# Sums over partition groups: two fp32 products replaced by one bf16 product of three parts

### What is the reference?

```python
def rmsnorm(x, g):
    xf = x.astype(jnp.float32)
    y = xf * lax.rsqrt(jnp.mean(xf * xf, axis=-1, keepdims=True) + EPS)
    return (y * g.astype(jnp.float32)).astype(x.dtype)

for i in range(DEPTH):
    h = rmsnorm(x, pre_norm[i])
    m = even_layer(h, ...) if i % 2 == 0 else odd_layer(h, ...)
    x = x + rmsnorm(m, post_norm[i])
```

### What does the change do?

Each sum of squares is split on VectorE into three bf16 parts, which together hold nearly the fp32 value (EPS/4 is added to the rest, so that it comes out as EPS over the 4 partitions). TensorE multiplies the 24 columns of parts by a bf16 copy of blk in one product, and "var" adds the three parts of the result. ORDER stays as it is: VectorE's four new operations come at the step "ssum", and TensorE's product at that step waits for the last of them.

```diff
+        blkb = sb("blk_bf", [128, 128], BF16)
+        ssp = sb("ss_parts", [128, 2, 24], BF16)
+        ssr = sb("ss_rest", [128, 2, 8], F32)
...
                 elif kind == "ssum":
                     if k == NPE and j == 0:
-                        e.wait_ge(s_blk, 16)
-                    e.wait_ge(a_sq, nSq["sq", k, 2 * j + 1])
+                        e.wait_ge(d_blk, 1)
+                    e.wait_ge(d_p3, nSum1["var", k, j])
                     bank_free(s, "q")
-                    e.matmul(out=bank(s, "q")[:, 0:8], lhsT=blk, rhs=c_ss(k, 8 * j, 8 * j + 8), start=True,
+                    e.matmul(out=bank(s, "q")[:, 0:24], lhsT=blkb[:, :], rhs=ssp[:, j, :], start=True,
                              stop=True).then_inc(p_ss, 1)
...
                     e.wait_ge(p_ss, 2 * (k - NPE) + j + 1)
-                    e.tensor_scalar(out=c_var(k, lo, hi), in0=bank(("ssum", k, j), "q")[:, 0:8], scalar1=EPS,
-                                    scalar2=None, op0=ALU.add).then_inc(d_var, 1)
+                    e.tensor_reduce(out=c_var(k, lo, hi), in_=bank(("ssum", k, j), "q")[:, 0:24].rearrange(
+                        "p (t c) -> p c t", t=3), op=ALU.add, axis=mybir.AxisListType.X).then_inc(d_var, 1)
+                elif kind == "ssum":
+
+                    n = nSum1["var", k, j]
+                    ss, part = c_ss(k, 8 * j, 8 * j + 8), lambda t: ssp[:, j, 8 * t:8 * t + 8]
+                    if n == 1:
+                        e.wait_ge(s_blk, 16)
+                        e.tensor_copy(out=blkb[:, :], in_=blk).then_inc(d_blk, 1)
+                    if n > 2:
+                        e.wait_ge(p_ss, n - 2)
+                    e.wait_ge(a_sq, nSq["sq", k, 2 * j + 1])
+                    e.tensor_copy(out=part(0), in_=ss).then_inc(d_p0, 1)
+                    e.wait_ge(d_p0, n)
+                    e.scalar_tensor_tensor(out=ssr[:, j, :], in0=ss, scalar=EPS / 4, in1=part(0), op0=ALU.add,
+                                           op1=ALU.subtract).then_inc(d_p1, 1)
+                    e.wait_ge(d_p1, n)
+                    e.tensor_copy(out=part(1), in_=ssr[:, j, :]).then_inc(d_p2, 1)
+                    e.wait_ge(d_p2, n)
+                    e.tensor_tensor(out=part(2), in0=ssr[:, j, :], in1=part(1), op=ALU.subtract).then_inc(d_p3, 1)
```

More of the change, by code:

```diff
@@ L254, in build_nc @@
         d_var, d_xs, d_hT, d_halo, d_h, d_g, d_c1, d_c2, d_xh, d_sum, d_pool, d_edge, d_yb, d_bn, d_agg, \
-            d_lnv, d_nm, d_sv, d_uz, d_pv, d_to, d_pg, d_tr, d_gm = [
+            d_lnv, d_nm, d_sv, d_uz, d_pv, d_to, d_pg, d_tr, d_gm, d_blk, d_p0, d_p1, d_p2, d_p3 = [
                 sem(n) for n in ("dve_var", "dve_xs", "dve_hT", "dve_halo", "dve_h", "dve_g", "dve_c1", "dve_c2",
                                  "dve_xh", "dve_sum", "dve_pool", "dve_edge", "dve_yb", "dve_bn", "dve_agg",
-                                 "dve_lnv", "dve_nm", "dve_sv", "dve_uz", "dve_pv", "dve_to", "dve_pg", "dve_tr", "dve_gm")]
+                                 "dve_lnv", "dve_nm", "dve_sv", "dve_uz", "dve_pv", "dve_to", "dve_pg", "dve_tr", "dve_gm", "dve_blk", "dve_hi",
+                                 "dve_rest", "dve_mid", "dve_lo")]
         g_r, g_c0, g_ya, g_lr, g_yh, g_pr, g_add = [
```

### What does the profiler show before the change?

One profiled execution on the slowest core, in us unless ns is written; L12 is line 12 of the kernel. 1 busy time (PEld: TensorE's weight loads), 2 busy tenths in 40 slices (PEclk: granted clock), 3 DMA queues, 4 the chain that ended last, 5 costly groups with the idle time before them and its releaser, 6 DMA issues.

```text
span 939.0 us, 16128 instructions; the slowest of 8 cores (937.6 to 939.0 us)
## 1 busy us (share of the span) xinstructions
PE 921.6 (98%) x4670; PEld 435.8 (46%) x4670; DVE 588.0 (63%) x992; ACT 426.5 (45%) x1103; POOL 426.4 (45%) x376
## 2 busy tenths in 40 slices
PE   6999999999999999999999999999999999999997
PEld 3544444444444444444444444444444444444443
DVE  3576687968768786886845455463555644555435
ACT  4263554353463535445264354544545355353312
POOL 5333435544443444435536463543535535355342
PEclk9999999999999999999999999999999999999999
DMA  9999353395244243524979535244243333331142
GB/s 177 171 206 227 113 127 131 104 179 180 68 146 109 84 135 96 174 68 113 215 166 195 143 113 135 73 130 112 97 129 118 108 90 118 108 135 45 56 147 112
DMA packets 58294, 120.98 MB, mean 129 GB/s; under 512 B 6608, under 2 KB 35536, under 8 KB 58208
## 3 DMA queue, kind: packets, MB, share of 16 engines
q1 hardware_dynamic: 52880, 103.04, 36.5%
q0 software_dynamic: 5328, 16.91, 11.8%
HBM read 103.28 MB, written 33.55 MB: 146 GB/s over the span
## 4 chain that ended last, share of the span: by engine, by line
PE 91%; DMA 4%; issue 1%; ACT 1%; POOL 1%; DVE 1%; DVEq 0%; SPq 0%; POOLq 0%; ACTq 0%
PE psG L445 54%; PE psO L589 22%; PE psG L546 12%; DMA ring<-x 2%; DMA Win<-win 2%; PE psG L559 2%; PE psG L589 1%; POOL small L957 0%; ACT xs L617 0%; PE psG L523 0%; ACT xs L625 0%; DVE tmpw L800 0%; DVE hT L734 0%; ACT xs L633 0%; PE psG L568 0%
## 5 line engine op out<-in xcount | busy, mean ns | idle before, releaser
L445 PE MATMUL psG<-hT,Win 128*128 128x512 bf16 (+1 forms) x2592 | 569.8, 376 | 1.2 <-DMA Win<-win 1.0
L445 PEld LDWEIGHTS psG<-hT,Win 128*128 128x128 bf16 x2592 | 250.6, 98 | 285.1 <-issue 4.0
L993 POOL TENSOR_TENSOR ring<-ring,tmpo 128x1024 f32<-128x1024 f32 x60 | 147.9, 2466 | 83.7 <-DVE tmpo L922 83.6
L700 ACT ACTIVATE tmpo<-psO 128x1024 f32<-128x1024 f32 x60 | 61.3, 1021 | 123.6 <-PE psO L589 123.6
L589 PE MATMUL psO<-Wout,yT 128*128 128x512 bf16 x512 | 115.7, 379 | 0.0
L987 POOL TENSOR_TENSOR small<-small 128x1 f32<-128x1 f32 x64 | 42.9, 670 | 156.8 <-DVE small L898 154.0
L546 PE MATMUL psG<-Wv,hT 128*128 128x512 bf16 x512 | 113.1, 379 | 0.0
L625 ACT ACTIVATE xs<-ring,small 128x256 bf16<-128x256 f32 x224 | 93.5, 498 | 25.4 <-POOL small L957 25.4
L589 PE MATMUL psO<-Win,yT 128*128 128x512 bf16 x464 | 104.9, 379 | 0.0
L673 ACT ACTIVATE vbuf<-psG,small 128x512 bf16<-128x512 f32 x64 | 46.3, 773 | 118.9 <-DVE small L838 118.9
L982 POOL TENSOR_TENSOR yT<-tmpa,tmps 128x512 bf16<-128x512 f32 x64 | 80.7, 1270 | 32.9 <-DVE tmps L844 32.5
(11 more groups left out here) (87 smaller groups left out, 774.6 us busy)
## 6 DMA issues: line engine op xcount, KB each, us to landing
ring<-x SPq DMA_DIRECT2D x72, 512.0 KB, 5.9
ring<-x SPq DMA_DIRECT2D x224, 128.0 KB, 4.2
x<-ring SPq DMA_DIRECT2D x32, 512.0 KB, 3.3
out<-ring SPq DMA_DIRECT2D x31, 512.0 KB, 2.7
Win<-win POOLq DMA_DIRECT2D x8, 512.0 KB, 13.3
Win<-winz POOLq DMA_DIRECT2D x8, 512.0 KB, 13.1
Wout<-wout POOLq DMA_DIRECT2D x4, 512.0 KB, 24.8
Wv<-winv POOLq DMA_DIRECT2D x4, 512.0 KB, 13.3
```

The source lines that it names most:

```text
L445: i = e.matmul(out=dst, lhsT=Win[:, slot, dk, :], rhs=rhs[:, dk, :], start=(dk == 0), stop=(dk == 7))
L700: e.activation(out=tmpo[nOut[s] % 2][:, :], in_=pso(k, j), func=AF.Square, scale=RD, accum_out=c_pss(k, j)).then_inc(a_po, 1)
L993: e.tensor_tensor(out=x_in[:, :], in0=x_in[:, :], in1=tmpo[n % 2][:, :], op=ALU.add).then_inc(g_add, 1)
```

### How fast was the old version?

| what | value |
|---|---|
| median of 3 runs | 939.61 us |
| profiled execution: its own time, its span | 940.49 us, 939.0 us |
| TensorE, VectorE, ScalarE, GpSimd busy | 98%, 63%, 45%, 45% of the span |
| chain that ended last | PE 91%, DMA 4%, each other engine 1% or less |
| TensorE's granted clock, mean of a core | 0.996 to 0.999 |
| ssum on TensorE | 28 pairs of fp32 products, 128x8; no idle time before them |
| VectorE's "var" (L716) | 28 times, median 157 ns |

### What happened to the run time?

New time over old: 1.1833, so slower.

| | before | after |
|---|---|---|
| median | 939.54 us | 1111.85 us |
| profiled execution: its own time, its span | 940.49, 939.0 us | 1111.44, 1109.9 us |
| TensorE busy, and without work (span less busy) | 921.6, 17.4 us | 970.6, 139.3 us |
| granted clock, mean of a core | 0.996 to 0.999 | 0.941 to 0.948 |

The kernel is slower: the ratio is 1.1833, with a 95% interval of 1.1819 to 1.1847. The span grew by 170.9 us, of which 121.9 us is time in which TensorE does nothing and 49.0 us is time in which it is busy longer, with less work to do.

The account below looks back on a forecast made before the run. TensorE, busy 98% of the span, was taken as the bound. Distances of 73 us plus 29 us for the four operations made 102 us; less 3 and about 8, 939.6 + 91 gave about 1030 us, range 998 to 1050.

Parts of the forecast that it names:

- the main mechanism: At the 28 ssums TensorE's product newly waits for VectorE's four late operations; the wait goes straight into the end, 102 us.
- the small gain: At the 28 ssums, one bf16 product replaces two fp32 ones costing 4 us; 3 us were taken off.
- the backlog: VectorE's work left over from earlier steps, partly worked off while TensorE is held back; about 8 us taken off.
- The distances: How far VectorE came behind TensorE's product at each ssum: 4.6, 1.5 or 0.94 us, 73 us over 28.
- Step that failed first: TensorE around the ssums: 102 us of added waits were priced, with no term for slower products.
- Step that failed second: VectorE catches up while TensorE is held back, above all at the second ssum, 7.0 us behind before; about 8 us off.
- A term left out: VectorE's four operations per ssum were priced at about 0.15 us each, 29 us with hand-overs, with no term for hold-ups.

### Why was the prediction wrong?

The forecast was slower by about 90 us, to 1030 us; the change cost 172 us (939.5 to 1111.9 us), and the range of 998 to 1050 us did not hold it. The direction and the main mechanism were right; two steps of the sum failed, a term was left out of it, and the small gain did not come. Of the 82 us by which the forecast fell short, about 49 are slower products of TensorE, 18 held-up operations of VectorE, 8 the backlog and 3 the gain.

**The main cause, right.** The prediction held that a new wait goes straight into the end. TensorE has no idle time to give (it was busy for 98% of the span), and the change makes its small product wait for operations that VectorE does at its own place in its fixed order, where it is behind TensorE. TensorE now waits 28 times for the last operation of the split, 121.1 us in all. With a single VectorE copy ahead of the old fp32 products, and none of the split, the kernel took 1077.56 us, 138 us of the 172; with the whole split kept and only TensorE's product placed later in the list it took 978.79 us, 133 us less than the changed kernel. So it is above all the wait at this place that costs. The rest of the split with its product accounts for the other 34 us, and VectorE has room for the added work.

**The distances, right.** The forecast took each wait as the distance by which VectorE was behind before, 73 us in all, and about 1.05 us for the four operations. It held where nothing disturbed VectorE: 0.94 us became 2.02, and 4.64 us became 5.78 in most blocks, so 1.08 and 1.14 us more, and 28 x 1.08 is 30 us. From the start of the first operation to the product it is 1.24 us (290.53 to 291.77): the four start about 0.27 us apart, and the product 0.42 us after the last. The wait is shorter by the difference, as it is counted from the modelled end of the product before, 0.17 us after the point at which the next would have started. The estimate of 1.05 us was partly luck: with hand-overs of 0.25 us beside operations of 0.15 us, as it was worded, the chain is 1.4 to 1.6 us; the rows show 0.27 us for an operation and its hand-over together.

**Step that failed first: that TensorE's work keeps its speed.** The sum had only waits in it. TensorE's granted clock falls behind its idle stretches: it was 0.50, the level of 1.2 GHz, in a stretch of 4.8 us that begins 0.6 us after a wait of 4.7 us, and behind a wait of 5.85 us 16 products took 5.71 us instead of 3.62. TensorE's busy time rose from 921.6 to 970.6 us, and these 49 us are the largest part of what the forecast missed. With extra products that filled the waits the clock was 0.993 to 0.996 again and the kernel took 1072.85 us, 39.0 us less. In that run the extra products of the very first sum stood in the wrong place and cost 8.9 us, and the other 27 stretches that they filled were in all 3 us shorter, so by my estimate the clock's share is 39 + 9 - 3, about 45 us. The page "TensorE: Matmul & The Clock Gate" of the Trainium skill says under "What's actually happening" that "the default state is throttled, and activity releases the throttle"; the trace agrees, with 0.50 behind the wait and 1.00 later in layer 1.

**Step that failed second: 8 us back from VectorE's backlog.** The forecast took off 8 us because VectorE would catch up while TensorE waits. Next to none of it came. The longest distance, 7.0 us, became a wait of 7.71 us, only 0.4 us less than with the 1.08 us of the chain, although TensorE had stood still for 7.20 us not long before. In the last four blocks of the changed kernel the waits repeat at 5.78 and 4.74 us within 0.01 us, so no backlog shrinks: the distance is made anew in each block, by what VectorE, GpSimd and ScalarE do after TensorE's latest products.

**A term left out: the small operations do not always take 0.17 us.** The first of the split averaged 0.604 us and the second 0.378 us, against medians of 0.17 us, which is 12.1 + 5.9 = 18 us over the 28. The forecast priced all of them undisturbed. These 18 us fall above all on the second sum of a layer-1 block, where both end with operations of GpSimd and the wait is 4.74 us instead of about 2.6, and on the first sum of the first layer-1 block, where one cast took 3.03 us and the distance of 0.95 us became a wait of 4.88. With it the waits add up: 73 + 30 + 18 = 121 us, as measured. The hold-up is read from coinciding ends, 20 of 20 in the changed kernel, and was not isolated by a run of its own, so its cause is not shown. The page "SBUF — State Buffer" of the Trainium skill tells under "SBUF: two separate sides" of a port pair that VectorE and GpSimd share as an exclusive lock: an operation of VectorE in a two-port mode, or with two SBUF inputs while GpSimd's operation reads SBUF, stands still until GpSimd's has ended if that one started first. The rows agree with it: 1.34 us for a cast that started 1.03 us after GpSimd's addition and ended 0.03 us after it, while an operation that read PSUM took its usual 0.68 us beside the same addition.

**The gain, none behind a wait.** The forecast took off 3 us for one bf16 product in place of two fp32 ones. The size was right where TensorE does not wait: with the product placed later in the list that is so at 13 of the 28 sums, and there the next product starts 0.03 us after it, instead of 0.14 us, which over 28 would be 3 us. Behind a wait it starts 0.13 to 0.34 us after it, which in the changed kernel makes 6.8 us against 3.9 before, a loss of 3 us.

**The split without most of the waits.** With the product placed later, the kernel took 978.79 us with the split, and 951.4 and 951.8 us with the old product and no split. On a core with complete records the difference of 27 us is 22 us of idle time and 4 us of busy time of TensorE more.

What stays open is how these 27 us could be avoided; no order was tried in which both the wait and the meeting with GpSimd are gone.

### What carries over to other kernels?

An operation put between two engines is priced by where its engine stands at that point of the order, and not by its duration: measure how far it is behind the engine that would wait, for every occurrence, before moving work to it. When the engine at the limit is TensorE, price its waits twice: here 121 us of waits brought 49 us of slower products, 0.4 us for each us of idle time. Where a new wait can't be avoided, put independent products between the request and its use, and check the small operations' mean against their median, since a mean of 0.604 beside a median of 0.172 us tells that something holds them.

### What did the runs show that was not expected?

- Waits of about 2 us were enough to bring the lower clock in some blocks and not in others, in one and the same kernel: 32 products behind a wait of 2.02 us took 8.75 us in one block, at a clock of 0.80, and 7.07 us behind one of 2.03 us in another, at 1.00. Behind each of the 17 waits of 4.7 us or more the products took longer; behind the 11 of 2.0 to 3.3 us they did in 5 cases.
- Filling the waits with 510 products whose results are thrown away made the changed kernel 39 us faster.
- A copy of 8 columns on VectorE, 0.172 us by its median, took up to 3.04 us.
- The same small bf16 product delays the next one by 0.03 us in an unbroken stream of products and by 0.13 to 0.34 us behind a wait.
